# A hybrid decoder trunk on one core: the second norm's transposes between the memory's key chunks, other PSUM banks, an earlier weight load, fewer identity products

## The edit

- TensorE does the second norm's 24 transposes in groups of six after the key chunks 2 to 5; they go to banks 2 to 7 (`x_bank`). ScalarE and VectorE write `xT` and its parts inside `memory()`.
- The first block of values uses banks 2 and 3, the second 0 and 1; the queries use banks 4 and 5. The wait for the last eviction of the values moves behind the queries.
- The first slot of cross output weights is loaded after the scores of the last sample item, the other three where all four were; their halves are made inside the attention loop. The projection waits for the last attention output ahead of its k = 6.
- The identity products after the transposes, with their wait, go in all norms; the 12 ahead of them stay for the norms 0, 2 and 3. In every norm ScalarE's part is cut into five pieces instead of three.
- `both` is written earlier on VectorE.

```diff
--- before.py
+++ after.py
@@ -280,7 +280,7 @@
         sd_done = signal("sd_done", 4)
         par_done = signal("par_done", 4)
         norm_dve = signal("norm_dve", 12)
-        norm_act = signal("norm_act", 8)
+        norm_act = signal("norm_act", 12)
         xt_psum = signal("xt_psum", 32)
         x_act = signal("x_act", 16, 1)
         x_dve = signal("x_dve", 16, 1)
@@ -340,6 +340,10 @@
 
             return view(ps[r0:r1, b, 0:1], [[1, n]])
 
+        def x_bank(u, m):
+
+            return 2 + m % 6 if u == 1 else m
+
         def layer_of(ap, l):
 
             return ap[bass.ds(l, 1)].rearrange("a p c -> (a p) c")
@@ -514,16 +518,19 @@
                 HEAD, XO = H_OUT // 2, H_XO // 2
                 pos, index = 0, {"w16": 0, "w11": 0}
                 for name, count in (("w16", 22), ("w11", 16), ("w16", RING), ("w16", HEAD - RING), ("w16", XO - HEAD),
-                                    ("w16", 4), ("w16", 22), ("w11", 16)):
+                                    ("w16", 1), ("w16", 3), ("w16", 22), ("w11", 16)):
                     if pos == POS_MIX + HEAD:
                         pool.wait_ge(o_psum.sem, o_psum.upto(l, after("win_dec", 3)))
                     elif pos == POS_MIX + XO:
+                        pool.wait_ge(s_psum.sem, s_psum.upto(l, after("cross_dec", 3)))
+                    elif pos == POS_MIX + XO + 1:
                         pool.wait_ge(xv_psum.sem, xv_psum.upto(l, 4))
                     whole = count // RING * RING
-                    with pool.Fori(0, whole // RING) as turn:
-                        i = turn * RING
-                        for j in range(RING):
-                            load(name, (pos + j) % RING, i + (pos + j), i + (index[name] + j))
+                    if whole:
+                        with pool.Fori(0, whole // RING) as turn:
+                            i = turn * RING
+                            for j in range(RING):
+                                load(name, (pos + j) % RING, i + (pos + j), i + (index[name] + j))
                     for j in range(whole, count):
                         load(name, (pos + j) % RING, pos + j, index[name] + j)
                     pos += count
@@ -639,7 +646,7 @@
                     place = int(q >= H_XO)
                     return m_high[place][:, q % 2, :], m_low[place][:, q % 2, :]
 
-                def chunks(q0, high, low, n, free, even, x_at=None, midway=None):
+                def chunks(q0, high, low, n, free, even, x_at=None, midway=None, bank0=0):
 
 
                     for m in range(KD):
@@ -654,9 +661,11 @@
                                 midway(m)
                             if k == 4 and q0 + m == 0:
                                 pe.wait_ge(lo_first.sem, lo_first.upto(l, 2))
+                            if k == 6 and q0 + m == H_XO:
+                                pe.wait_ge(o_done.sem, o_done.upto(l, NI))
                             if m == 0 and k % 2 == 0 and x_at is not None:
                                 pe.wait_ge(lo_x.sem, lo_x.upto(l, x_at + k // 2 + 1))
-                            last = three(ps[:, m % 2, 0:n], wh[:, c], wl[:, c], high[:, k, :], low[:, k, :],
+                            last = three(ps[:, bank0 + m % 2, 0:n], wh[:, c], wl[:, c], high[:, k, :], low[:, k, :],
                                          k == 0, k == KD - 1)
                         last.then_inc((w_used if m % 2 else even).sem, 1)
                         yield m
@@ -696,28 +705,24 @@
                         pass
                     back_to_tokens(u, KD - 1)
 
-                def stay_awake(n):
-
-                    for _ in range(n):
-                        mm(ps[:, 0, 0:P], ident[:], ident[:], start=True, stop=True)
+                def transposed(m, bank):
+
+                    for g in range(3):
+                        w = min(P, T - P * g)
+                        last = tr(ps[:, bank, P * g:P * g + w], tok[0:w, g, P * m:P * m + P])
+                    last.then_inc(xt_psum.sem, 1)
 
                 def back_to_features(u):
 
-                    more = u < 3 or l < L - 1
-                    if u != 1 and more:
-                        stay_awake(12)
+                    if u < 3 or l < L - 1:
+                        for _ in range(12):
+                            mm(ps[:, 0, 0:P], ident[:], ident[:], start=True, stop=True)
                     for m in range(KD):
                         if m in (0, 3, 4):
                             pe.wait_ge(norm_dve.sem, norm_dve.upto(l, 3 * u + (1, 0, 0, 2, 3)[m]))
-                        if m in (0, 4):
-                            pe.wait_ge(norm_act.sem, norm_act.upto(l, 2 * u + m // 4 + 1))
-                        for g in range(3):
-                            w = min(P, T - P * g)
-                            last = tr(ps[:, m, P * g:P * g + w], tok[0:w, g, P * m:P * m + P])
-                        last.then_inc(xt_psum.sem, 1)
-                    if more:
-                        pe.wait_ge(x_act.sem, x_act.upto(l, 4 * u + 1))
-                        stay_awake(10)
+                        if m in (0, 2, 4):
+                            pe.wait_ge(norm_act.sem, norm_act.upto(l, 3 * u + m // 2 + 1))
+                        transposed(m, m)
 
                 def projections():
                     def free(m):
@@ -741,15 +746,25 @@
                     def free(m):
                         if m >= 2:
                             pe.wait_ge(mk_act.sem, mk_act.upto(l, m - 1))
-                    for _ in chunks(H_MK, mem_high, mem_low, 256, free, mk_psum):
-                        pass
+                    for m in chunks(H_MK, mem_high, mem_low, 256, free, mk_psum):
+                        if m == 2:
+                            pe.wait_ge(norm_dve.sem, norm_dve.upto(l, 6))
+                            pe.wait_ge(norm_act.sem, norm_act.upto(l, 6))
+                        elif m == 5:
+                            pe.wait_ge(x_act.sem, x_act.upto(l, 5))
+                            pe.wait_ge(x_dve.sem, x_dve.upto(l, 5))
+                        if 2 <= m < 6:
+                            for c in (2 * m - 4, 2 * m - 3):
+                                transposed(c, x_bank(1, c))
 
                     def block_read(n):
-                        read = mv_dve if n else mk_act
-                        pe.wait_ge(read.sem, read.upto(l, 2 if n else 8))
+                        if n == 0:
+                            pe.wait_ge(x_act.sem, x_act.upto(l, 8))
+                            pe.wait_ge(x_dve.sem, x_dve.upto(l, 8))
+                        else:
+                            pe.wait_ge(mk_act.sem, mk_act.upto(l, 8))
                     flat = [t[:, :, :].rearrange("p k t -> p (k t)") for t in (mem_high, mem_low)]
-                    blocks(H_MV, flat[0], flat[1], 256, 2, (0, 0), block_read, mv_psum)
-                    pe.wait_ge(mv_dve.sem, mv_dve.upto(l, 4))
+                    blocks(H_MV, flat[0], flat[1], 256, 2, (2, 0), block_read, mv_psum)
 
                 def entries_in(kind, n):
 
@@ -1016,15 +1031,15 @@
                 retention()
                 project(1, H_OUT)
                 memory()
-                back_to_features(1)
                 def free(m):
                     if m >= 2:
                         pe.wait_ge(qx_act.sem, qx_act.upto(l, m - 1))
-                for _ in chunks(H_XQ, x_high, x_low, T, free, qx_psum, 8):
+                for _ in chunks(H_XQ, x_high, x_low, T, free, qx_psum, 8, bank0=4):
                     pass
+                pe.wait_ge(mv_dve.sem, mv_dve.upto(l, 4))
                 pe.wait_ge(qx_act.sem, qx_act.upto(l, 8))
                 attention(len(MIXER), NI)
-                pe.wait_ge(o_done.sem, o_done.upto(l, NI))
+                pe.wait_ge(o_done.sem, o_done.upto(l, NI - 1))
                 project(2, H_XO)
                 back_to_features(2)
                 ffn_in(1)
@@ -1101,7 +1116,7 @@
                     fn(m_high[place][:, q % 2, :], ring[:, pos % RING, 1024 * (q % 2):1024 * (q % 2) + 1024], ACT.Copy)\
                         .then_inc(hi_m.sem, 1)
 
-                def norm(u, fill=None, before=()):
+                def norm(u, before=()):
 
                     for q in before:
                         high_half(q)
@@ -1111,19 +1126,24 @@
                     act.wait_ge(var_done.sem, var_done.upto(l, u + 1))
                     fn(lnst[:, :, 1], lnst[:, :, 0], ACT.Sqrt, scale=ALPHA ** 2).then_inc(sd_done.sem, 1)
                     act.wait_ge(par_done.sem, par_done.upto(l, u + 1))
-                    for g, i in ((1, 0), (2, 0), (1, 1)):
+                    for g, c0, c1 in ((1, 0, 256), (2, 0, 256), (1, 256, 512), (2, 256, 512), (1, 512, 1024)):
                         w = min(P, T - P * g)
-                        last = fn(tok[0:w, g, 512 * i:512 * i + 512], ps[0:w, 2 + 2 * g + i, :], ACT.Identity,
+                        last = fn(tok[0:w, g, c0:c1], banks(2 + 2 * g, 0, w, 1024)[:, c0:c1], ACT.Identity,
```

(66 more changed lines are left out.)

## The program it belongs to

```python
def prompt_trunk(...):
    for l in range(DEPTH):                       # DEPTH = 2
        x = ffn_sublayer(x, ffn1_in[l], ffn1_out[l], ln_g[l, 0], ln_b[l, 0])
        aq, ak, av, ag, bq, bk, bv, cq, ck, cv = project_mixers(x, w_in[l])
        ...                                      # retention, dilated window, differential attention
        x = mixer_merge(x, o_a, ag, o_b, o_c, lam_init, diff_subln_g[l], w_out[l], ln_g[l, 1], ln_b[l, 1])
        mk = (mem @ w_xk[l]).reshape(B, N_MEM, H_X, DH_X)
        mv = (mem @ w_xv[l]).reshape(B, N_MEM, H_X, DH_X)
        x = cross_sublayer(x, mk, mv, w_xq[l], w_xo[l], ln_g[l, 2], ln_b[l, 2])
        x = ffn_sublayer(x, ffn2_in[l], ffn2_out[l], ln_g[l, 3], ln_b[l, 3])

def cross_sublayer(x, mk, mv, w_q, w_o, g, b):
    q = (x @ w_q).reshape(B, T, H_X, DH_X)
    s = jnp.einsum('bthd,bmhd->bhtm', q, mk) * DH_X ** -0.5
    o = jnp.einsum('bhtm,bmhd->bthd', jax.nn.softmax(s, axis=-1), mv).reshape(B, T, D_MODEL)
    return layer_norm(DEEPNORM_ALPHA * x + o @ w_o, g, b)
```

## The kernel as it stood

| | before |
|---|---|
| median of 3 runs | 1967.23 us (1963.71 to 1976.07) |
| profiled execution, its own time | 1961.15 us |
| span of its profile | 1959.5 us |
| mean granted TensorE clock | 0.953 |
| TensorE matmul busy | 1780.1 us (91% of the span) |
| VectorE busy | 927.4 us (47%) |
| ScalarE busy | 665.1 us (34%) |
| chain that ended last, by engine | PE 81%, DVE 7%, DMA 6%, ACT 3% |

### One profiled run, no edit

One profiled execution on the slowest core, in us unless ns is written; L12 is line 12 of the kernel. 1 busy time (PEld: TensorE's weight loads), 2 busy tenths in 40 slices (PEclk: granted clock), 3 DMA queues, 4 the chain that ended last, 5 costly groups with the idle time before them and its releaser, 6 DMA issues.

```text
span 1959.5 us, 30107 instructions
## 1 busy us (share of the span) xinstructions
PE 1780.1 (91%) x12442; PEld 1624.0 (83%) x12442; DVE 927.4 (47%) x1497; ACT 665.1 (34%) x913; POOL 114.3 (6%) x220
## 2 busy tenths in 40 slices
PE   7999999877889789999999999997679896999997
PEld 6999998546877489999999999884469674999997
DVE  5555354544533355553455534454445433555433
ACT  3332232332333233332243322433423331433322
POOL 0000100000000000000000001000000000000000
PEclk9999999998898899999999999998979897999998
DMA  6443463685343533443424434537833444244342
GB/s 233 150 150 124 143 228 131 231 311 223 108 169 120 230 126 129 150 136 130 164 98 147 150 125 161 202 129 276 334 132 125 177 172 172 89 149 149 130 146 73
DMA packets 62899, 319.41 MB, mean 163 GB/s; under 512 B 8922, under 2 KB 11354, under 8 KB 37706
## 3 DMA queue, kind: packets, MB, share of 16 engines
q0 software_dynamic: 31104, 205.53, 29.9%
q1 hardware_dynamic: 31690, 112.36, 15.3%
HBM read 307.08 MB, written 10.79 MB: 162 GB/s over the span
## 4 chain that ended last, share of the span: by engine, by line
PE 81%; DVE 7%; DMA 6%; ACT 3%; issue 1%; SPq 1%; DVEq 0%; ACTq 0%; POOLq 0%
PE ps L571 20%; PE ps L573 20%; PE ps L572 20%; PE ps L538 4%; PE ps L683 2%; PE ps L685 2%; PE ps L684 2%; DMA ring<-in_wkv 2%; PE ps L864 1%; DMA ring<-in_ckv 1%; PE ps L891 1%; PE ps L702 1%; DVE bn L1379 1%; SPq L428 1%; DMA cache<-in_dkv 1%
## 5 line engine op out<-in xcount | busy, mean ns | idle before, releaser
L571 PE MATMUL ps<-x_high,w_high 128*128 128x320 f32 x1408 | 437.8, 311 | 5.2 <-DVE w_low L1324 5.2
L572 PE MATMUL ps<-x_low,w_high 128*128 128x320 f32 x1408 | 436.9, 310 | 0.0
L573 PE MATMUL ps<-x_high,w_low 128*128 128x320 f32 x1408 | 436.8, 310 | 0.0
L1052 ACT ACTIVATE w_high<-ring 128x2048 fp32r<-128x2048 f32 (+1 forms) x152 | 256.7, 1690 | 473.3 <-PE ps L573 472.5
L1324 DVE TENSOR_TENSOR w_low<-ring,w_high 128x2048 fp32r<-128x2048 f32 (+1 forms) x152 | 305.5, 2011 | 147.4 <-ACT w_high L1052 147.1
L571 PEld LDWEIGHTS ps<-x_high,w_high 128*128 128x128 f32 x1408 | 266.0, 189 | 6.4 <-DVE w_low L1324 6.4
L572 PEld LDWEIGHTS ps<-x_low,w_high 128*128 128x128 f32 x1408 | 266.1, 189 | 0.0
L573 PEld LDWEIGHTS ps<-x_high,w_low 128*128 128x128 f32 x1408 | 266.0, 189 | 0.0
L571 PE MATMUL ps<-h_high,w_high 128*128 128x320 f32 x704 | 220.3, 313 | 6.2 <-DVE h_low L1359 6.2
L1331 DVE TENSOR_TENSOR m_low<-ring,m_high 128x1024 fp32r<-128x1024 f32 x110 | 134.7, 1225 | 189.2 <-ACT m_high L1101 189.0
L510 POOL DMA_DIRECT2D ring<-in_w x216 | 114.1, 528 | 1808.1 <-PE ps L573 1264.3
(11 more groups left out here) (287 smaller groups left out, 2501.4 us busy)
## 6 DMA issues: line engine op xcount, KB each, us to landing
ring<-in_w POOLq DMA_DIRECT2D x152, 1024.0 KB, 5.0
ring<-in_w POOLq DMA_DIRECT2D x64, 704.0 KB, 4.3
cache<-in_dkv SPq DMA_DIRECT2D x64, 256.0 KB, 5.9
ring<-in_dkv SPq DMA_DIRECT2D x64, 256.0 KB, 4.3
cache<-in_ckv SPq DMA_DIRECT2D x8, 2048.0 KB, 10.8
ring<-in_ckv SPq DMA_DIRECT2D x8, 2048.0 KB, 8.3
cache<-in_wkv SPq DMA_DIRECT2D x8, 1536.0 KB, 7.9
ring<-in_wkv SPq DMA_DIRECT2D x8, 1536.0 KB, 7.9
```

The source lines that it names most:

```text
L571: mm(out, wh, xh, start=first, stop=False)
L572: mm(out, wh, xl, start=False, stop=False)
L573: return mm(out, wl, xh, start=False, stop=last)
L1052: fn(w_high[:, pos % 2, 0:n], ring[:, pos % RING, 0:n], ACT.Copy).then_inc(hi_w.sem, 1)
```

## Timing with the edit

Faster: a run takes 3.8% less time than it did.

The changed kernel took 1893.24 us (median of 4 runs, 1880.01 to 1896.85), the kernel before 1965.47 us in the same comparison (1959.42 to 1976.07). The ratio is 0.9615, with a 95% interval of 0.9551 to 0.9679: about 72 us less.

The account below looks back on a forecast made before the run. TensorE was taken to bound these stretches, with gaps waiting for VectorE or doing products nobody reads. 2 x (4.7 + 10.0 + 7.6 + 1.5) + 11 + 4 = 63 us saved, so about 1904 us, range 1886 to 1926.

Parts of the forecast that it names:

- Queries, with the transposes moved out of their way: Between last value product and first query product: moving 24 transposes between key chunks saves 10.0 us a layer.
- Values, with other banks for the second block: Second block of value products: other banks end a 3.70 us wait and some 1 us of slow products, 4.7 a layer.
- Cross output, with weights loaded sooner: Last cross-attention values: wait falls from 6.64 to 0.80 us, 7.6 us a layer; about 1.5 more at the projection's start.
- Identity products taken out and finer norm pieces: At the norms: removing identity products gives about 11 us; finer pieces some 0.6 us, six times, counted as 4.
- five places on the path: Identity products after the norms' transposes cost 2.50 us, five times on the path: about 11 us saved.
- The other side: Transposes between key chunks hold the clock at 0.50 through keys and values: 92 us back, about 1996 us; slower 0.03.

## Afterwards

### Why the prediction was right, and where its terms were off

The forecast was 1904 us, 1886 to 1926; the changed kernel took 1893 us. Its direction was right, and so was the mechanism of its three largest terms. One term was missing and one was too large; that these two errors partly cancel in the sum is luck.

The main cause: in both layers TensorE no longer stands, or runs at half its clock, between the last value product and the first query product. Before, 14.6 us lay there: 3.6 us of waiting for the values' evictions, 7.1 us of transposes and 4.2 us of identity products at a granted clock of about 0.50 (rows overlap by some tenths). After, the first query product follows the last value product at once, and the transposes stand between key chunks, in four groups of 1.16 us. Other banks for the values took out 6.8 us more of waits and slow products a layer. Together this memory part made the way from the second norm's square root to the last query copy 16.7 and 18.4 us shorter in the two layers, 35 of the 70.6 us between the two profiles. With the memory part of the change alone the kernel took 1919.2 us against 1958.1, which is 38.9 us less.

Point by point:

- *Queries, with the transposes moved out of their way: forecast 10.0 us a layer.* The gap of 14.6 us went, and the stretch of the keys grew by 4.7 and 3.2 us: 9.9 and 11.4 us net. Of the 11.4 us, 1.5 are the clock: it fell to 0.50 for 3.4 us within the keys in both layers before, but only in the first layer after, and a pass with that fall takes 1.5 us longer (29.03 against 27.53). ScalarE and VectorE took the additional evictions and splits in the key chunks without holding TensorE: in the changed kernel's trace its key chunks from the third on follow each other with no wait.
- *Values, with other banks for the second block: forecast 4.7 us a layer.* The second block starts without the 3.70 us wait and without slow products behind it. In ScalarE's timeline of the first layer, the high halves that follow the two products around it are 8.08 us apart before (572.38 to 580.46) and 2.80 after: 5.3 us. Another 1.5 us, the wait of the first block for the last key copy, went too and was left out of the sum. (The 0.39 us that the prediction set against the first product's 0.77 was read from a query's row; value products at full clock take 0.39 to 0.40 as well.)
- *Cross output, with weights loaded sooner: forecast 7.6 + 1.5 us a layer.* From the last exponential to the third norm's square root 8.0 and 9.4 us less. With this part alone taken out of the changed kernel the waits of 6.70 and 1.51 us returned, and the stretch took 50.65 and 50.74 us instead of 41.22 and 39.81; the whole time, 1902.8 us, lies above the changed kernel's but does not measure the part alone. In the first layer of the changed kernel the last values still took 3.39 us instead of 1.97, with the clock at 0.66 from 662 to 667 us.
- *Identity products taken out and finer norm pieces: forecast 11 + 4 us.* This term was too large. The first and third norms gave 9.0 us in the two layers, the end of the last norm 1.1. The finer pieces were put at 0.6 us in each of six norms, and no row was given for it. They gave about that, but in four norms: in the run with the identity products put back, the first norms were still 0.4 and 0.7 us shorter than in the kernel before, and the third norm with a full clock 0.4 us. At the second norms they gave nothing: the keys' stretch is the same, 29.03 and 27.53 us, with and without them. At the end of the last norm, the four profiles with finer pieces were 0.4 to 1.1 us shorter, but there the clock also fell later, so what the pieces gave stays open. One step failed outright: the prediction counted five places on the path for the identity products, but at the fourth norm of the first layer the products filled a wait that was there anyway. In the two timelines of TensorE, first before and then after:

```profile
987.86 0.42 PE L571 MATMUL ps<-x_high,w_high 128*128 128x320 f32 x1 [3.62 <-DVE w_low L1324]
```

```profile
958.19 0.64 PE L578 MATMUL ps<-x_high,w_high 128*128 128x320 f32 x1 [6.09 <-DVE w_low L1351]
```

The wait for the next layer's first weights grew from 3.62 to 6.09 us, by the 2.5 us that were taken out. At the other four places, putting the products back cost 1.5, 1.5 and 2.0 us, where the forecast took some 2.2 us for each, and 4.9 us in one pass in which the clock fell to 0.64.

- *Missing: the earlier copies into `x_both` on VectorE.* The prediction put them at nothing, and they were worth 9.1 us: 4.7 and 4.4 us between the feature-major projection and the gate. The row that shows it stands in the waits of TensorE before:

```profile
PE ps L683 <- issue: 5.8, 2, 2.9
```

The engine named is "issue", so it looks like nothing that could be taken away. It was TensorE waiting for `x_both`, whose copies stood behind a memset and seven low halves on VectorE: the row is gone from the changed kernel's waits, and with the copies alone put back late, the wait of 2.88 us and 4.7 to 5.9 us a layer came back.

- *The other side.* The transposes between key chunks could have held the clock at 0.50 through keys and values, at 46 us a layer. It was 0.62 in 4.5 us of the first layer's keys and 1.00 in the rest. The clock is not the whole gain either: in the kernel before, 16 identity products in the old wait kept it at 1.00, and 10.4 of the 14.6 us stayed.
- *Given back.* Mixers' attention took 5.7 us more in the two layers, cross-attention up to its last exponential 5.0 us less. TensorE waits there for cache entries from DMA, and over the seven profiles taken, in which the code of these stretches differs little, mixers' attention took 117.6 to 128.9 us in a layer. So these two are put down to no part of the change.

The terms that missed (9.1 us more from the copies, 3 us more from the first value block, 5 us less from norms and identity products) nearly make up the difference between the forecast 63 us and the spans' 70.6.

### What to carry to other kernels

Where an engine waits between two stages because the later one needs the earlier one's buffers and inputs, move the small work that makes the inputs (here 24 transposes and their evictions) into the middle of the stage ahead, and give the later stage other banks: that was worth 16.7 and 18.4 us in the two layers here, against 4 us for only keeping the clock up in the old order. Before counting the removal of filler work as a gain, look at what ended the wait behind it: where that was something else, the filler turns into waiting, as it did at one of five places. A wait whose releaser is "issue" deserves a look in the code at what that engine waits for.

### What the runs showed of the hardware

The granted clock of the same code differs from one pass to the next, and so does its time. In the run with the copies into `x_both` put back, the third norm of the second layer, whose code and waits are those of the changed kernel, took 13.05 us from its square root to the first SiLU; in the first layer of that run, and in both layers of the changed kernel, it took 10.44. Busy time by stretch, second layer, of that run and then of the changed kernel:

```profile
1633.00:1638.00 5.00, 5.00 (x21) 2.90 (x21) 3.69 (x6) 4.61 (x8) 0.00 (x0) 0.68 0.00 0
1638.00:1643.00 5.00, 5.00 (x25) 5.00 (x24) 3.98 (x4) 2.02 (x2) 0.00 (x0) 0.63 0.00 0
```

```profile
1631.80:1636.80 5.00, 5.00 (x30) 3.59 (x30) 4.42 (x7) 4.87 (x9) 0.00 (x0) 1.00 0.00 0
1636.80:1641.80 5.00, 5.00 (x34) 4.73 (x33) 3.06 (x3) 2.07 (x3) 0.00 (x0) 1.00 0.00 0
```

The shares lie between the two levels, half and full clock, because a fall or a rise lies inside the stretch. Ahead of both stood the same 12 identity products, a wait of 0.65 us and 24 transposes. Why the clock fell in the one pass and not in the other, no run here shows. The keys behave alike: 29.03 us in one layer of the changed kernel, 27.53 in the other, with 0.62 and 1.00 in the 4.5 us around the start of the first transposes. So a single stage of some ten us is compared over several passes, and a difference of 1.5 or 2.6 us is first looked up in the clock. The Trainium skill ("TensorE: Matmul & The Clock Gate", Part 1) says that the default state is throttled and that activity releases the throttle; the run with 16 additional identity products agrees, with 1.00 where the kernel before had 0.50.
